# Expert weights loaded as single rows of 4 KB, in place of row pairs of 8 KB

## The edit

The mapping of the contraction rows to partitions changes from `(q p k)` to `(k p)`. For gate and up, a unit still holds 256 rows of one expert, but partition p now holds rows p and p+128, each 4 KB, which lie 512 KB apart in HBM. For down, a unit now holds 128 rows of each of two experts, with the two rows of a partition 4 MB apart; TensorE waits for two units ahead of each of the 8 row blocks and releases two after it, where it waited for four and released four in every second block. The gather and the transposes read 128 neighbouring columns, and `pair_cols` goes. The bytes loaded, the number of transfers, their order by group and the number of matmuls stay.

```diff
--- before.py
+++ after.py
@@ -992,10 +992,6 @@
         B_GU, B_HT, B_DN, B_GA, B_PT = (0, 1), 2, (3, 4), (5, 6), 7
         SC_BANK = ((5, 6), (3, 4))
 
-        def pair_cols(row, k):
-
-            return row.rearrange("p (q n r) -> p q r n", n=P, r=2)[:, k // 2, k % 2, :]
-
         def moe_tensor(pe, m, gen):
             us = moe_u[m]
             pe.wait_ge(misc_in, MISC)
@@ -1029,7 +1025,7 @@
                         pe.wait_ge(gatebc_ready, m + 1)
                     for i in range(NT):
                         last = nc.tensor.matmul(ps[B_GA[k // 4]][:, (k % 4) * P:(k % 4 + 1) * P],
-                                                pair_cols(x3[:, i, :], k), pick[:, i, :],
+                                                x3[:, i, k * P:(k + 1) * P], pick[:, i, :],
                                                 start=(i == 0), stop=(i == NT - 1))
                     if k % 4 == 3:
                         last.then_inc(gathered, 1)
@@ -1061,7 +1057,7 @@
                         pe.wait_ge(hT_ready, g * 2 + (m * 8 + pair))
                     pe.wait_ge(h_ready, g * 4 + (m * 16 + 2 * pair + 2))
                     for c in range(4):
-                        last = nc.tensor.transpose(ps[B_HT][:, c * P:(c + 1) * P], pair_cols(hmid[:, pair, :], c), ident)
+                        last = nc.tensor.transpose(ps[B_HT][:, c * P:(c + 1) * P], hmid[:, pair, c * P:(c + 1) * P], ident)
                     last.then_inc(hT_psum, 1)
 
                 gate_up(0)
@@ -1074,19 +1070,17 @@
 
                 pe.wait_ge(hT_ready, g * 2 + (m * 8 + 2))
                 for f in range(KD):
-                    ud = us[32 + f // 2 * GROUP:32 + (f // 2 + 1) * GROUP]
-                    if f % 2 == 0:
-                        for u in ud:
-                            pe.wait_ge(slot_landed[u.slot], u.landed_at(g))
+                    ud = us[32 + 2 * f:34 + 2 * f]
+                    for u in ud:
+                        pe.wait_ge(slot_landed[u.slot], u.landed_at(g))
                     half, fh = f // 4, f % 4
                     for c in range(2):
                         for j in range(GROUP):
                             at = fh * P + (j % 2) * 64 + half * 32
                             last = nc.tensor.matmul(ps[B_DN[c]][32 * j:32 * j + 32, :], hT[:, j // 2, at:at + CAP],
-                                                    slot(ud[j], 2)[:, f % 2, c * HALF:(c + 1) * HALF],
+                                                    slot(ud[j // 2], 2)[:, j % 2, c * HALF:(c + 1) * HALF],
                                                     start=(f == 0), stop=(f == KD - 1), tile_position=(0, 32 * j))
-                    if f % 2:
-                        last.then_inc(unit_done, GROUP)
+                    last.then_inc(unit_done, 2)
 
                 pe.wait_ge(pickT_ready, g + (m * NGROUP + 1))
                 pe.wait_ge(eout_act, g + (m * NGROUP + 1))
@@ -1215,14 +1209,14 @@
                         for n, name in enumerate(("moe_w_gate", "moe_w_up")):
                             u = us[8 * j + 2 * part + n]
                             wait_slot(u, g)
-                            src = a[name][m, g * GROUP + j].rearrange("(q p k) f -> p q (k f)", p=P, k=2)
-                            sp.dma_start(slots[u.slot], src[:, part, :]).then_inc(slot_landed[u.slot], 16)
-                for q in range(KD // 2):
-                    for j in range(GROUP):
-                        u = us[32 + q * GROUP + j]
+                            src = a[name][m, g * GROUP + j].rearrange("(k p) f -> p k f", p=P)
+                            sp.dma_start(slot(u, 2), src[:, 2 * part:2 * part + 2, :]).then_inc(slot_landed[u.slot], 16)
+                for f in range(KD):
+                    for pair in range(2):
+                        u = us[32 + 2 * f + pair]
                         wait_slot(u, g)
-                        src = a["moe_w_down"][m, g * GROUP + j].rearrange("(q p k) d -> p q (k d)", p=P, k=2)
-                        sp.dma_start(slots[u.slot], src[:, q, :]).then_inc(slot_landed[u.slot], 16)
+                        src = a["moe_w_down"][m, bass.ds(g * GROUP + 2 * pair, 2), f * P:(f + 1) * P, :]
+                        sp.dma_start(slot(u, 2), src.rearrange("e p d -> p e d")).then_inc(slot_landed[u.slot], 16)
 
 
 
```

## The computation

```python
def ec_moe(x, w_router, w_gate, w_up, w_down):      # 16 experts, D = FF = 1024, cap = 32
    aff = softmax(einsum('bnd,de->bne', x, w_router))
    gates, idx = lax.top_k(jnp.swapaxes(aff, 1, 2), cap)
    xin = x[bidx, idx]
    h = silu(einsum('becd,edf->becf', xin, w_gate)) * einsum('becd,edf->becf', xin, w_up)
    out = einsum('becf,efd->becd', h, w_down) * gates[..., None]
    return jnp.zeros_like(x).at[bidx, idx].add(out)
```

## Baseline

| | |
|---|---|
| Time, median of 3 runs | 1915.78 us (1914.48 to 1918.5) |
| Time of the profiled execution | 1915.78 us |
| Its span in the trace | 1914.0 us |
| TensorE matmul busy | 1423.0 us (74%) |
| VectorE busy | 694.6 us (36%) |
| ScalarE busy | 438.1 us (23%) |
| DMA: packets, bytes, mean rate | 146430, 532.28 MB, 278 GB/s |
| Chain that ended last | TensorE 48%, DMA 30%, VectorE 12%, SyncE's DMA issues 5% |

### Its profile

The page is one execution under the profiler, slowest core; times in us unless marked ns, Lnnn a source line. Parts: engine busy times, 40 slices in busy tenths (PEclk is TensorE's granted clock), DMA queues, the critical chain, the costliest instruction groups (busy, mean ns, idle before and its releaser), DMA issues.

```text
span 1914.0 us, 22017 instructions
## 1 busy us (share of the span) xinstructions
PE 1423.0 (74%) x8542; PEld 913.6 (48%) x8542; DVE 694.6 (36%) x1049; ACT 438.1 (23%) x645; POOL 158.0 (8%) x101
## 2 busy tenths in 40 slices
PE   7986756565564689865664756656999979689995
PEld 6775112121121365641211212114899978579995
DVE  5655001010100466640100101006555565775555
ACT  3442000000000243320000100002343434533342
POOL 2103000000000202030000000003200030030001
PEclk9986878788788899967787878777999989789998
DMA  9616999999999723369999999996355635015550
GB/s 316 168 67 239 389 423 424 424 425 425 424 424 424 257 83 132 130 256 423 424 425 425 424 424 424 425 409 220 131 172 180 228 124 176 22 67 186 187 175 22
DMA packets 146430, 532.28 MB, mean 278 GB/s; under 512 B 10061, under 2 KB 73805, under 8 KB 97101
## 3 DMA queue, kind: packets, MB, share of 16 engines
q1 hardware_dynamic: 143668, 527.07, 70.1%
q10 hardware_dynamic: 1176, 2.36, 0.8%
q0 software_dynamic: 1536, 2.18, 0.4%
HBM read 528.96 MB, written 2.62 MB: 278 GB/s over the span
## 4 chain that ended last, share of the span: by engine, by line
PE 48%; DMA 30%; DVE 12%; SPq 5%; ACT 2%; issue 2%; POOL 0%; POOLq 0%; DVEq 0%; ACTq 0%
PE bank L1573 13%; DMA xT<-in_moe_w_down 11%; PE bank L565 10%; DMA ring<-in_moe_w_up 8%; DMA xT<-in_moe_w_up 7%; PE bank L1589 6%; DMA ring<-in_moe_w_down 4%; PE bank L1054 4%; PE bank L1085 3%; SPq L1225 3%; PE bank L462 3%; PE bank L1031 2%; SPq L1219 2%; DVE w_lo L529 1%; DVE y L330 1%
## 5 line engine op out<-in xcount | busy, mean ns | idle before, releaser
L529 DVE TENSOR_TENSOR w_lo<-ring,w_hi 128x1024 fp32r<-128x1024 f32 x212 | 268.9, 1272 | 273.8 <-ACT w_hi L524 266.7
L524 ACT ACTIVATE w_hi<-ring 128x1024 fp32r<-128x1024 f32 x212 | 223.6, 1058 | 365.9 <-PE bank L1573 163.3
L1573 PE MATMUL bank<-xT_hi,w_hi 128*128 128x256 f32 x704 | 201.4, 286 | 1.4 <-DVE w_lo L529 1.4
L1573 PE MATMUL bank<-xT_lo,w_hi 128*128 128x256 f32 x704 | 200.8, 285 | 0.0
L1573 PE MATMUL bank<-xT_hi,w_lo 128*128 128x256 f32 x704 | 200.7, 285 | 0.0
L1054 PE MATMUL bank<-ring,arena 128*32 128x512 f32 x1024 | 143.0, 701 | 62.2 <-DMA ring<-in_moe_w_up 62.2
L1180 DVE TENSOR_TENSOR arena<-arena,bank 64x512 f32<-64x512 f32 x32 | 22.1, 691 | 447.0 <-ACT arena L1119 447.0
L353 POOL TENSOR_TENSOR x_tok<-y,gb 128x1024 f32<-128x1024 f32 x16 | 42.4, 2651 | 1542.0 <-ACT y L340 1530.8
L1054 PE MATMUL bank<-moe_slots,arena 128*32 128x512 f32 x512 | 120.0, 757 | 66.1 <-DMA moe_slots<-in_moe_w_up 33.4
L1085 PE MATMUL bank<-ring,arena 128*32 128x512 f32 x512 | 90.2, 868 | 73.9 <-DMA ring<-in_moe_w_down 73.9
L1573 PEld LDWEIGHTS bank<-xT_hi,w_hi 128*128 128x128 f32 x704 | 136.8, 194 | 5.7 <-issue 3.0
(11 more groups left out here) (280 smaller groups left out, 2465.3 us busy)
## 6 DMA issues: line engine op xcount, KB each, us to landing
ring<-in_moe_w_gate SPq DMA_DIRECT2D x64, 1024.0 KB, 25.6
ring<-in_moe_w_up SPq DMA_DIRECT2D x64, 1024.0 KB, 26.1
ring<-in_moe_w_down SPq DMA_DIRECT2D x64, 1024.0 KB, 26.8
arena<-in_moe_w_gate SPq DMA_DIRECT2D x32, 1024.0 KB, 26.3
moe_slots<-in_moe_w_up SPq DMA_DIRECT2D x32, 1024.0 KB, 27.3
moe_slots<-in_moe_w_gate SPq DMA_DIRECT2D x32, 1024.0 KB, 25.6
moe_slots<-in_moe_w_down SPq DMA_DIRECT2D x32, 1024.0 KB, 27.5
arena<-in_moe_w_down SPq DMA_DIRECT2D x24, 1024.0 KB, 26.7
```

Source lines behind the costliest of these rows:

```text
L524: nc.scalar.activation(dst, raw, ACT.Copy).then_inc(hi_ready, 1)
L529: nc.vector.tensor_tensor(lo, raw, hi.bitcast(F32), ALU.subtract).then_inc(split_ready, 1)
L1573: last = nc.tensor.matmul(ps[2 * s + f][:, n * SEQ:(n + 1) * SEQ], w_parts[wp][:, buf, k * P:(k + 1) * P], (xT_hi3, xT_lo3)[xp][:, k, :], ...
```

## Forecast, written ahead of the run

The prediction took both expert layers to be bound by their weight loads. It added 12 us for smaller packets to 1915.8 us and took off 5 us for shorter tails: 1923 us, range 1907 to 1942.

## Timing with the edit

New time over old: 1.0084, so slower.

The kernel after takes 1931.03 us (1930.88 to 1931.94) against 1915.13 us; the ratio is 1.0084, 95% interval 1.0069 to 1.0098. So it is slower by 15.9 us, where 7 us were forecast. The profiled execution's span is 1930.4 us against 1914.0.

The account below looks back on a forecast made before the run.

Parts of the forecast that it names:

- What bounds the stage: Both expert layers: bound by weight loads, all 16 DMA engines busy at 424 to 425 GB/s while TensorE waits for units.
- The cost of smaller packets: Expert weight loads: 4 KB packets at 418 to 419 GB/s in place of 424.5, 1.4% more, about 12 us.
- two bursts of 1.6 and 2 us: Dense FFN's down weights, already in 4 KB packets: short bursts with the engines busy, at 420 and 418 GB/s.
- 869 us of stream: Both expert layers: 369 MB of weight loads on the path at 424.5 GB/s.
- 352 units that the forecast counted on the path: Expert layers: of 192 units of 1.05 MB a layer, 16 fit the slots before its first product, leaving about 176.
- the forecast's slow case: Expert loads: two rows 512 KB or 4 MB apart in each transfer might read worse; at 412 GB/s, 1937 us.
- The shorter tails: End of each expert layer: two units and 16 records left after the change, 2.7 us less a layer, 5 us in both.
- The gather and the transposes: Plain column reads in the gather and transposes: change no term, as they run beside loads.

## Afterwards

### Why the size was missed: the cost of a 4 KB packet

The direction was right, and 1931 us lies within the stated range, but the forecast was 7 us slower and the kernel is 16 us slower.

**What bounds the stage: right.** The forecast took both expert layers to be bound by their weight loads. The DMA engines were busy without a gap before and after, and both streams grew in the ratio of the rates.

**The cost of smaller packets: the step that failed.** It was sized by 418 to 419 GB/s for 4 KB packets, from two bursts of 1.6 and 2 us, and gave 12 us. The sustained rate was 414 GB/s against 424, and the two streams of weights, each from a layer's gather to its last landing, took 916.5 us in place of 894.3: 22 us more. (The forecast took 869 us of stream for the 894; that makes less than 1 us of the miss.) Twenty windows of 2 us in the saturated stream of the changed kernel, from 300 us on, read 401 to 426 GB/s, and its slices of 10 us 408 to 422, so two bursts of 2 us and less could not tell 414 from 419. A difference of 1.3% was read out of samples that scatter by 3%. Another estimate was at hand in the trace of the kernel before. Full packets of 8 KB at 424.5 GB/s and 1 KB packets at 348 GB/s take 308.8 and 47.1 ns on one of 16 engines, which gives a fixed cost of 9.7 ns a packet, 159 ns for 4 KB, 412 GB/s and 27 us. The true cost lay between the two and nearer to this one: 8 added packets per engine and unit, 7.5 ns each, and the 352 units that the forecast counted on the path make 21 us.

**The main cause, shown alone.** The kernel before, with its loads only cut into packets of at most 4 KB and every address as it was, took 1931.4 us against 1913.86, at 414 GB/s, and its last units landed within 0.05 us of those of the changed kernel. Cut into 2 KB it took 1986.7 us at 393 GB/s. And the changed kernel, with its units loaded in 8 KB packets, took 1908.3 us at 424 GB/s. So the loss comes from the number of packets: 7.5 to 8.1 ns for each one added, with the bytes unchanged.

The Trainium skill, "DMA: Bandwidth & Descriptors", section "Why small descriptors are slow (HBM only)", states a fixed overhead of about 3 cycles per packet, and 32 bytes of descriptor beside it. At the 850 MHz and 32 bytes a cycle of that page of the Trainium skill these are 3.5 and 1.2 ns, an estimate of 4.7 ns. The traces agree that there is a fixed cost, but measure 7.5 to 8.1 ns; the measurement decides. The same page of the Trainium skill, section "Where 436 GB/s comes from", gives 435.2 GB/s as the ceiling of the 16 ports into SBUF. An estimate from this ceiling of the Trainium skill and 7.9 ns a packet, fitted to these runs, is 424, 414 and 394 GB/s for 8, 4 and 2 KB, and the runs show 424, 414 and 393.

**The addresses: no cost.** That rows 512 KB or 4 MB apart might read worse was the forecast's slow case. With 4 KB packets, the rate from neighbouring and from distant rows was the same in every 10 us slice within 2 GB/s.

**The shorter tails: right with 8 KB packets, less sure with 4 KB.** Waiting for two units, not four, at the end of a layer was to give back 5 us. With the 8 KB loads the whole rest of the change gained 5.6 us (ratio 0.997, interval 0.996 to 0.998). With the 4 KB loads, going back to the coarse waits cost only 1.4 us, 1936.5 against 1935.1, and the two ranges overlap. About half of the gain goes back through TensorE's granted clock. From the last landing of a layer to the end of the scatter of its results, the traces have 9.9 us at both layer ends with the coarse waits and 6.5 us at both with the finer waits and 8 KB loads. With the finer waits and 4 KB loads they have 9.4 and 6.5 us in one execution, 8.1 and 9.4 us in another: part of the 16 down records, or the 8 scatter records behind them (5.9 us in place of 3.7), ran at the lower clock. So 3.9 and 2.3 us were left of 6.8. The forecast took it that fewer records meant only less time. What sets the clock at these places is not shown, nor that this is the whole difference between 5.6 and 1.4 us in the medians; the scatter of the times is as large.

**The gather and the transposes: right.** Plain columns in place of every second one changed no time of the whole that can be seen. They were not tried alone; the run with 8 KB loads bounds all of it together with the waits at a gain of 5.6 us. The weight loads of the 64 transposes did get faster, 141 ns (median) in place of 209, beside loads that take longer.

**How well the size is known.** The changed kernel was slower by 15.9 us in one set of executions and by 22.5 in another. In both traces its streams are longer by 21 to 22 us. The rest is in other parts: in the first trace an earlier start, which is not explained, gives back 2.4 us, and in the second the part behind the last landing of layer 1 is 5 us longer than in the first.

### What to carry to other kernels

When a stage is bound by DMA, price a change of packet size by a line through two sustained rates of different size in the same trace, time per packet against bytes, and not by a short burst at the new size: here the line gave 27 us and the burst 12, where 22 were lost. Keep the rows that follow each other in HBM in one partition, so that one packet carries them: here twice the packets cost 2.4% of the rate, and that outweighed finer waits. The two can be chosen apart; the finer waits with 8 KB loads were the fastest form tried (1908.3 us), though with rows that did not match the products.

### What the runs showed of the hardware

A packet's fixed cost is still visible going from 8 to 4 KB: 424 to 414 GB/s, and to 393 GB/s at 2 KB, with all 16 engines busy. The saturated rate is not flat: with 4 KB packets it swings between 408 and 423 GB/s with a period of some 40 us, the time of one round of the 16 slots, alike in two kernels with different addresses; why was not tried. With a shorter run of matmuls behind a wait, the next ones were sometimes at the lower clock: 8 records took 5.9 us at a mean granted clock of 0.63 where they took 3.7 us at 1.00 elsewhere. And TensorE's weight loads for the 128 x 128 fp32 transposes took 209 ns (median) with every second column and 141 ns with neighbouring ones, alike in each of the traces.
